# Two-part weights for the last branch and output blocks of a two-layer encoder, and bias loads issued ahead of weight loads

## The chip, the cores and the metric

The kernel runs on all 8 cores of one Trainium2 chip. Each core computes the 128 rows of the output that are its own, from a window of 1024 rows that ends with them; every core reads all the weights. The time is the device time in microseconds of the slowest core.

## What is computed

Two layers, each one pre-normed sub-layer with two attention branches, on 1024 rows of width 1024, all in float32:

```python
for l in range(DEPTH):                                   # 2
    h = rmsnorm(x, norm_g[l])
    qa, ka, va, za, qb, kb, vb, zb, ga, gb = split(h @ w_in[l])
    ya = chunked_relbias_attention(qa, ka, va, rel_bias[l])   # 8 heads, 9 chunks of 64 keys
    ya = (ya * silu(za)) @ w_a_out[l]
    yb = sliding_window_sink_gqa(rope(qb), rope(kb), vb, sinks[l])
    yb = (yb * silu(zb)) @ w_b_out[l]
    merged = sigmoid(ga) * ya + sigmoid(gb) * yb
    x = x + merged @ w_out[l]
return rmsnorm(x, final_g)
```

## The kernel before

**Tiling.** A core holds its rows as tiles of 128. Layer one (l = 0) works on the five last tiles, layer two (l = 1) on the last one, tile 7. Weights come as blocks of 128 output columns, `[128, 8, 128]` in float32 (512 KB), numbered 0 to 57 (`NW` = 58 a layer) in the order of use, and each has a slot of SBUF (`slot`): eight slots of `w_raw`, four each of `wx_raw`, `wo_raw` and `wy_raw`. "ab" blocks hold both branch projections, "out" blocks the output projection. `used(n)` is what a load into a slot waits for: the work on the block that had it.

**Two forms of a product.** A block is either used whole, as float32 on TensorE (`whole_pair`), or in two parts: a high part (the block rounded to the narrower fp32r type; on ScalarE or GpSimd, `split_hi`) and a low part (the block less its high part; on VectorE or GpSimd, `split_lo`), with three products for each slice of 128 of the contraction:

```python
def mm3(dst, stat, mov, first, last):
    pe.matmul(dst, stat[0], mov[0], start=first, stop=False)
    pe.matmul(dst, stat[0], mov[1], start=False, stop=False)
    return pe.matmul(dst, stat[1], mov[0], start=False, stop=last)
```

In layer two, `whole(n)` holds for the query, z, gate, "ab" and "out" blocks. They go two at a time, 256 columns, 8 slices a pair (4 for one branch of an "ab" pair).

**Steps.** Attention runs in steps (`steps(l)` on each engine). In layer two step s does the scores of unit s, a filling piece of a projection, the transposes of unit s - 2, the values product of unit s - 3 (`av`, which waits until the y of the unit before has been added up), and VectorE's additions of y of unit s - 4 (`y_add`). Units 0 to 7 are mixer A (one head each), 8 to 11 mixer B. Fillings are the keys at steps -1 to 2, the pair kB, vB at 3, qB at 4 and 5, and z and gate pairs at 6 to 15. Each engine takes its instructions in the written order: one that waits holds all behind it.

**Bias.** Each mixer-A head has a bias table of 320 KB in one of two buffers. GpSimd adds the chunk corners (`corners`) and then writes the bias plus pad row of a unit (`with_pad`, which counts `bm_done`); VectorE's row maximum (`maxes`) needs it, and the next unit's scores need that maximum. SyncE loads head h when the last unit of head h - 2 has its pad row, in its step behind that step's weight loads `LOAD_AT`; weight loads of a step wait for the piece that used the slot.

**Block 12 of layer one** (kB) is loaded with block 13 when step 25's piece is done; ScalarE makes both high parts at the end of step 26; GpSimd makes 12's low part at step 26, VectorE 13's at step 27; the piece that uses both fills step 28.

**The tail.** After the steps, TensorE runs 8 branch products in `BRANCH_ORDER` (c = column group of 256, branch), four transpose pairs of the merged row (`merge_transposes`) and the output rows (`out_row`, f = 0 to 3). VectorE gates each branch product (two instructions, then an addition) and counts `mm_done`. ScalarE copies the transposed merged row (`mg`). Product (c, br) for c >= 2 waits until (c - 2, br) is gated, since they share a bank of PSUM. The four last output blocks take the slots of the last four gate blocks and are loaded after them.

Of the kernel before, what the change touches and what calls it, by code (L numbers as in the profile page):

```python
# [8 lines left out]
F32 = mybir.dt.float32  # L9
# [276 lines left out]
for n, s in ((6, 3), (8, 6), (9, 9), (7, 13), (10, 15), (11, 18), (12, 26), (13, 26), (14, 29), (15, 31), (16, 35), (17, 36),  # L286
             (18, 41), (19, 42), (20, 46), (21, 47), (22, 49), (23, 50), (24, 52), (25, 53), (26, 56), (27, 58), (28, 60)):
    SPLIT_AT[0].setdefault(s, []).append(n)
# [9 lines left out]

def whole(n):

    return n >= NW and BLOCKS[1][n - NW][0] not in ("vA", "kA", "kB", "vB")


for n in range(BEFORE1, LATE1):
    if whole(n):
        continue
# [18 lines left out]
LOAD_AT[1][12] += range(OUT1, OUT1 + 4)  # L325
# [22 lines left out]
def build(nc, x, positions, norm_g, weights, rel_bias, sinks, final_g, rope_freq, pad, out):  # L348
    ctx = ExitStack()
    with ctx:  # L350
# [8 lines left out]
        def wait(eng, s, value):  # L359
            if value > 0:  # L360
# [13 lines left out]
        wx_raw = at("wx_raw", [P, 4, KC, P], F32, 156)  # L374
        xt = at("xt", [P, ST, D], F32, 156)
# [29 lines left out]
              None]  # L405
        mg = [[at("mg0_hi", [P, KC, NB], F32R, 40), at("mg0_lo", [P, KC, NB], F32R, 88)],
              at("mg1", [P, KC, P], F32, 144)]
        gate = [at(f"gate{i}", [P, NB], F32, 188 + 2.5 * i) for i in range(2)]
        merged = [at("merged0", [P, NB], F32, 193), at("merged1", [P, NB], F32, 60)]
        y1, z_row, merged_row = [h_f[0][:, :, i * P:i * P + P] for i in (0, 1, 3)]  # L410
        gate_row = [h_f[1][:, :, i * P:i * P + P] for i in (1, 2)]
# [57 lines left out]
        def hi_engine(n):  # L469
            return "act" if n <= 1 or n in IN_A or n in OUT0_LATE or (n >= BEFORE1 and n % 2) else "pool"  # L470

        def lo_engine(n):
            return "dve" if n <= 1 or n == W[0, "vB", 0] or (n >= BEFORE1 and n % 2) else "pool"

        SPLIT_ORDER = [*range(EARLY), *(n for s in sorted(SPLIT_AT[0]) for n in SPLIT_AT[0][s]),
                       *(n for n in range(LATE0, BEFORE1) if not whole(n))] + [n for s in sorted(SPLIT_AT[1]) for n in SPLIT_AT[1][s]]
        NTH = {n: i for i, n in enumerate(SPLIT_ORDER)}
# [12 lines left out]

        def w_side(n, count, k):

            s = slot(n)
            if s < SLOTS:
# [13 lines left out]
        def w_parts(n):  # L508

            s = slot(n)  # L510
            if s < SLOTS:
# [123 lines left out]
        def o_psum(l, f):  # L635
            return acc[:, ((0, 1, 6, 7, 5, 4, 6, 7, 5, 4), (6, 7, 0, 1))[l][f], :]
# [21 lines left out]
        def _(sp):  # L658
# [1236 lines left out]
```

## Time and profile before

| | before |
|---|---|
| median of the 3 runs shown | 771.95 us |
| lowest and highest of them | 736.61 and 803.59 us |
| the profiled execution's own time | 736.7 us |
| its span, slowest core (all cores 733.3 to 734.9) | 734.9 us |
| granted TensorE clock, mean by core | 0.997 to 0.999 |
| busy: TensorE, VectorE, ScalarE, GpSimd | 722.9, 373.9, 280.3, 360.3 us |

The page tells one execution on the slowest core. A matmul's end is modelled, and starts follow each other faster than durations; the distance of two starts is therefore the price of a matmul. "Idle" in square brackets is the time that the engine stood before an instruction, with what released it.

### The profile page before, as it was taken

The page shows a single profiled execution, that of the slowest core. Times are in us where ns is not written, and L with a number is a line of the kernel's source. Part 1 is how long each engine was busy: PE and PEld are TensorE (multiplying, and loading weights), DVE is VectorE, ACT ScalarE, POOL GpSimd, SP SyncE. Part 2 cuts the span into 40 slices and gives each one's busy share as a digit, 9 for nine tenths or more (in the row PEclk, how much of TensorE's full clock was granted, in tenths as well). Part 3 has the DMA queues.
Part 4 walks back from the last instruction along what each step waited for, and adds up shares of the span by engine and source line. Part 5 has one row for each costly group of instructions (what it writes and reads, how often), then busy time and mean ns, then how long its engine had stood idle before and what let it go on. Part 6 is the DMA issues. An engine that isn't in the chain of part 4 may idle for free.

```text
span 734.9 us, 12422 instructions; the slowest of 8 cores (733.3 to 734.9 us)
## 1 busy us (share of the span) xinstructions
PE 722.9 (98%) x4804; PEld 691.4 (94%) x4804; DVE 373.9 (51%) x901; ACT 280.3 (38%) x671; POOL 360.3 (49%) x333
## 2 busy tenths in 40 slices
PE   9999999999999999999999999999999999999996
PEld 7999999999999999999999999998888899978885
DVE  4954776675878877679311111112156335563332
ACT  5544765665555554444010101101322324443301
POOL 2535786564778358779455450760891025331000
PEclk9999999999999999999999999999999999999999
DMA  8433216211131041111222210425634045496770
GB/s 246 150 114 120 93 47 162 76 47 58 51 85 51 33 144 58 58 60 58 87 66 78 87 58 29 130 71 159 197 103 150 1 137 175 150 313 235 257 256 30
DMA packets 26076, 82.32 MB, mean 112 GB/s; under 512 B 3969, under 2 KB 4865, under 8 KB 26018
## 3 DMA queue, kind: packets, MB, share of 16 engines
q1 hardware_dynamic: 25874, 81.29, 35.2%
q8 instruction: 39, 0.64, 0.4%
q10 hardware_dynamic: 144, 0.23, 0.1%
q14 instruction: 19, 0.16, 0.1%
HBM read 79.76 MB, written 5.82 MB: 116 GB/s over the span
## 4 chain that ended last, share of the span: by engine, by line
PE 89%; DVE 5%; issue 3%; ACT 2%; POOL 1%; POOLq 0%; DVEq 0%; ACTq 0%
PE acc L924 21%; PE acc L925 21%; PE acc L926 21%; PE acc L985 6%; PE acc L965 3%; PE acc L1065 3%; PE acc L1052 2%; PE acc L1236 2%; PE acc L1249 2%; PE acc L937 2%; PE acc L1027 2%; PE acc L1028 1%; DVE pt L1689 1%; PE acc L1040 1%; PE acc L1156 1%
## 5 line engine op out<-in xcount | busy, mean ns | idle before, releaser
L924 PE MATMUL acc<-hTb,w_hi 128*128 128x320 f32 x576 | 178.8, 310 | 0.0
L926 PE MATMUL acc<-hTb,w_lo 128*128 128x320 f32 x576 | 178.0, 309 | 0.0
L925 PE MATMUL acc<-hTb,w_hi 128*128 128x320 f32 x576 | 178.0, 309 | 0.0
L798 POOL TENSOR_TENSOR w_lo<-w_raw,w_hi 128x1024 fp32r<-128x1024 f32 x59 | 146.4, 2481 | 8.8 <-ACT w_hi L1281 4.4
L792 POOL TENSOR_SCALAR w_hi<-w_raw 128x1024 fp32r<-128x1024 f32 x52 | 57.2, 1100 | 121.0 <-DMA w_raw<-weights 121.0
L925 PEld LDWEIGHTS acc<-hTb,w_hi 128*128 128x128 f32 x576 | 108.2, 188 | 0.0
L924 PEld LDWEIGHTS acc<-hTb,w_hi 128*128 128x128 f32 x576 | 108.2, 188 | 0.0
L926 PEld LDWEIGHTS acc<-hTb,w_lo 128*128 128x128 f32 x576 | 108.1, 188 | 0.0
L872 POOL TENSOR_SCALAR s<-s,small 128x640 f32<-128x640 f32 (+1 forms) x48 | 37.6, 783 | 77.6 <-DVE small L1677 77.5
L856 POOL TENSOR_TENSOR bm<-bias,pad_f 128x640 f32<-128x640 f32 (+1 forms) x48 | 74.0, 1544 | 0.9
L924 PE MATMUL acc<-w_hi,hTb 128*128 128x256 f32 (+1 forms) x216 | 66.6, 308 | 0.0
L926 PE MATMUL acc<-w_hi,hTb 128*128 128x256 f32 (+1 forms) x216 | 65.4, 303 | 0.0
L925 PE MATMUL acc<-w_lo,hTb 128*128 128x256 f32 (+1 forms) x216 | 65.3, 302 | 0.0
L1370 ACT ACTIVATE s<-s,small 128x640 f32<-128x640 f32 (+1 forms) x48 | 39.0, 812 | 66.0 <-DVE small L1661 65.9
L1689 DVE TENSOR_TENSOR pt<-acc,pt 128x384 fp32r<-128x384 f32 (+2 forms) x88 | 41.0, 504 | 32.9 <-ACT pt L1387 32.7
L1798 DVE SCALAR_TENSOR_TENSOR merged<-gate,acc 128x640 f32<-128x640 f32 x8 | 6.6, 822 | 100.2 <-PE acc L926 100.2
L1387 ACT ACTIVATE pt<-acc 128x384 fp32r<-128x384 f32 (+2 forms) x88 | 35.4, 450 | 31.5 <-PE acc L1052 31.2
L926 PEld LDWEIGHTS acc<-w_hi,hTb 128*128 128x128 f32 x216 | 41.2, 191 | 1.6
L925 PEld LDWEIGHTS acc<-w_lo,hTb 128*128 128x128 f32 x216 | 41.2, 191 | 1.4
L924 PEld LDWEIGHTS acc<-w_hi,hTb 128*128 128x128 f32 x216 | 41.2, 191 | 1.4
L1450 ACT ACTIVATE gate<-acc 128x640 f32<-128x640 f32 x16 | 11.3, 704 | 78.0 <-PE acc L926 78.0
L1661 DVE CUSTOM_DVE_ANT_0 s<-acc,bm 128x640 f32<-128x640 f32 (+1 forms) x48 | 38.1, 794 | 5.4 <-PE acc L1028 3.2
(230 smaller groups left out, 1564.3 us busy)
## 6 DMA issues: line engine op xcount, KB each, us to landing
w_raw<-weights SPq DMA_DIRECT2D x94, 512.0 KB, 4.5
wy_raw<-weights SPq DMA_DIRECT2D x12, 512.0 KB, 6.8
bias<-bias_dram SPq DMA_DIRECT2D x16, 320.0 KB, 4.6
xt<-x SPq DMA_DIRECT2D x8, 512.0 KB, 13.0
wo_raw<-weights SPq DMA_DIRECT2D x6, 512.0 KB, 8.2
bias_dram<-ext_dram SPq DMA_DIRECT2D x1, 2560.0 KB
xr<-x SPq DMA_DIRECT2D x5, 512.0 KB, 9.5
wx_raw<-weights SPq DMA_DIRECT2D x4, 512.0 KB, 9.4
```

Source lines behind the costliest of these rows:

```text
L792: pool.tensor_scalar(hi, raw, 1.0, 1.0, ALU.mult, ALU.mult).then_inc(hi_pool, 1)
L798: pool.tensor_tensor(lo, raw, hi.bitcast(F32), ALU.subtract).then_inc(lo_pool, 1)
L856: pool.tensor_tensor(bm_of(t)[:, 0:w], bias[head(t) % BIAS_BUFS][:, SW - w:SW], pad_f[:, k0:k0 + w], ALU.add).then_inc(bm_done, 1)
L872: pool.tensor_scalar(s, s, rinv[:, i, 0:1], 1.0, ALU.mult, ALU.mult).then_inc(pr_done, 1)
L924: pe.matmul(dst, stat[0], mov[0], start=first, stop=False)
L925: pe.matmul(dst, stat[0], mov[1], start=False, stop=False)
L926: return pe.matmul(dst, stat[1], mov[0], start=False, stop=last)
L985: mm = pe.matmul(bank(n)[:, 0:256], h7[:, k, :], whole_pair(x.blocks[0], k), start=k == 0, stop=k == KC - 1)
L1370: act.activation(s, s, ACT.Exp, bias=nmax[:, i, 0:1], scale=-1.0, accum_out=esum[:, i, 0:1]).then_inc(ex_done, 1)
L1387: act.activation(dst, src, copy).then_inc(ph_done, 1)
L1661: dve.tensor_tensor_reduce(s_of(t)[:, 0:w], scores_psum(t), bm_of(t)[:, 0:w], -SCALE, 3e38, ALU.add, ALU.min, nmax[:, i, 0:1]).then_inc(mx ...
L1689: dve.tensor_tensor(lo, src, hi.bitcast(F32), ALU.subtract).then_inc(pl_done, 1)
```

## The change

- "ab" blocks 4 to 7 (c = 2, 3) and all eight "out" blocks of layer two are used in two parts. High parts are made by ScalarE, low parts by VectorE in place of the raw block. The high parts have new places (`hi_place`), each with something to wait for (`hi_free`).
- Out blocks 0 to 3 are split at the ends of steps 12 to 15, one in each. The other eight (`TAIL_SPLITS`) are split after the steps: ScalarE makes all eight high parts before its first merge copy; VectorE makes the four "ab" low parts before its first gating, then one "out" low part ahead of each of c = 1, 2, 3 and the last at the end.
- What stands against them is in two parts too: y (`gated_row_hi`, `gated_row_lo`, 8 blocks of 128 x 128, a step after their gating) and the merged row (`merged_lo`, four).
- Out blocks 0 to 3 are loaded first in step 11, not last in step 12. The first output row has four blocks (512 columns).
- In layer two, a step's bias load comes ahead of its weight loads.
- Block 12 of layer one is split at step 25, not 26.

```diff
-for n, s in ((6, 3), ..., (12, 26), (13, 26), ...
+for n, s in ((6, 3), ..., (12, 25), (13, 26), ...
...
+PARTED = W[1, "ab", 4]
+PARTED_AT = {OUT1 + i: 12 + i for i in range(4)}
+TAIL_SPLITS = (*range(PARTED, PARTED + 4), *range(OUT1 + 4, OUT1 + 8))
...
-LOAD_AT[1][12] += range(OUT1, OUT1 + 4)
+LOAD_AT[1][11] = [*range(OUT1, OUT1 + 4), *LOAD_AT[1][11]]
...
+GATED1_AT = {s + 1: some for s, some in GATE_AT[1].items()}
...
+        def hi_free(eng, n):
+            if n < PARTED:
+                return
+            i = (n - PARTED) // 2
+            if i < 2:
+                eng.wait_ge(qk_done, OF_LAYER[1][FIRST_B[1]].g)
+            elif i < 5:
+                eng.wait_ge(pj_done, KV1 + 1)
+            else:
+                eng.wait_ge(av_done, END[1])
...
             def steps(l):
                 for s in range(STEP0[l], STEPS[l]):
+                    for h in range(HEADS + BIAS_BUFS, 2 * HEADS) if l else ():
+                        former = last_of_head(h - BIAS_BUFS)
+                        if former.i == s + 1:
+                            sp.wait_ge(bm_done, bm_no(former))
+                            load_bias(h)
                     for n in LOAD_AT[l].get(s, ()):
                         load(n)
...
                 if c >= 2:
-                    pe.wait_ge(mg_h, KC + c - 1)
+                    pe.wait_ge(mg_l, KC + c - 1)
...
+                if c >= 2:
+                    pe.wait_ge(*split_done(n))
+                    pe.wait_ge(*split_done(n + 1))
+                    pe.wait_ge(yg_l, 2 * HP + 4 * br + 4)
+                    pe.wait_ge(mm_done, 3 * (KC + c - 2) + br + 1)
...
+                for k in range(4 * br, 4 * br + 4):
+                    if c < 2:
+                        mm = pe.matmul(branch_psum(c, br), y1[:, k, :], whole_pair(n, k), start=k == 4 * br, stop=k == 4 * br + 3)
+                    else:
+                        mm = mm3(branch_psum(c, br), [v[:, k, :] for v in yg[1]], w_side(n, 2, k), k == 4 * br, k == 4 * br + 3)
...
             merge_transposes(2)
-            out_row(0, range(4))
+            out_row(0, 4, acc[:, 6, :], range(4))
             merge_transposes(3)
-            out_row(0, range(4, KC)).then_inc(o_done, 1)
-            for f in range(1, 4):
-                out_row(f, range(KC)).then_inc(o_done, 1)
+            out_row(0, 4, acc[:, 6, :], range(4, KC)).then_inc(o_done, 1)
+            out_row(4, 2, acc[:, 7, :], range(KC)).then_inc(o_done, 1)
+            pe.wait_ge(mm_done, 3 * (KC + 4))
+            out_row(6, 2, acc[:, 0, :], range(KC)).then_inc(o_done, 1)
...
+            def gated_row_hi(b):
+                act.wait_ge(zy_done, 2 * HP + b + 1)
+                act.activation(yg[1][0][:, b, :], y1[:, b, :], copy).then_inc(yg_h, 1)
...
+            for n in TAIL_SPLITS:
+                split_hi(n)
             for c in range(4):
                 act.wait_ge(mt_ps, c + 1)
...
+            def gated_row_lo(b):
+                dve.wait_ge(yg_h, 2 * HP + b + 1)
+                dve.tensor_tensor(yg[1][1][:, b, :], y1[:, b, :], yg[1][0][:, b, :].bitcast(F32), ALU.subtract).then_inc(yg_l, 1)
...
+            def merged_lo(c):
+                cols = slice(2 * c, 2 * c + 2)
+                dve.wait_ge(mg_h, KC + c + 1)
+                dve.scalar_tensor_tensor(out=mg[1][1][:, cols, :], in0=merge_psum(c).rearrange("p (k s) -> p k s", k=2), scalar=0.5,
+                                         in1=mg[1][0][:, cols, :].bitcast(F32), op0=ALU.mult, op1=ALU.subtract).then_inc(mg_l, 1)
+
+            for n in TAIL_SPLITS[:4]:
+                split_lo(n)
             dve.wait_ge(g2_out, len(G2))
             for c in range(4):
                 cols = slice(2 * c, 2 * c + 2)
+                if c == 3:
+                    merged_lo(0)
+                if c:
+                    split_lo(TAIL_SPLITS[c + 3])
                 for br in range(2):
...
+            for c in range(1, 4):
+                merged_lo(c)
+            split_lo(TAIL_SPLITS[7])
```

## Rows read from the trace of the kernel before

**Rows 1.** The page, part 1: engine, busy us (share of the span) x instructions.
```profile
PE 722.9 (98%) x4804; PEld 691.4 (94%) x4804; DVE 373.9 (51%) x901; ACT 280.3 (38%) x671; POOL 360.3 (49%) x333
```

**Rows 2.** What TensorE waited for, whole span: us in total, times, longest.
```profile
PE acc L1027 <- DVE small L1661: 1.4, 1, 1.4
PE acc L924 <- issue: 1.0, 1, 1.0
```

**Rows 3.** Timeline of GpSimd, steps 4 to 6 of layer two: start, us, what, [idle].
```profile
650.07 0.45 POOL L849 TENSOR_TENSOR bias<-bias,corner 128x128 f32<-128x128 f32 x1 [10.22 <-DMA bias<-bias_dram]
650.60 1.55 POOL L856 TENSOR_TENSOR bm<-bias,pad_f 128x640 f32<-128x640 f32 x1
652.12 0.80 POOL L872 TENSOR_SCALAR s<-s,small 128x640 f32<-128x640 f32 x1
```

**Rows 4.** Bias loads: head 14's issue on SyncE; landing times of all six.
```profile
639.46 0.38 SPq L684 DMA_DIRECT2D bias<-bias_dram  x1
...
DMA to landing us min/median/max: 4.5/6.2/13.9
```

**Rows 5.** Timeline of VectorE and TensorE at step 7 of layer two.
```profile
652.32 0.82 DVE L1661 CUSTOM_DVE_ANT_0 s<-acc,bm 128x640 f32<-128x640 f32 x1 [1.42 <-POOL bm L856]
...
653.20 0.44 PE L1027 MATMUL acc<-k,q_st 128*128 128x384 f32 x1 [1.37 <-DVE small L1661]
```

**Rows 6.** Steps 25 to 28 of layer one: weight landing, then ScalarE, VectorE, TensorE.
```profile
w_raw<-weights SPq DMA_DIRECT2D x2, 512.0 KB, 4.7
...
181.94 1.99 ACT L1281 ACTIVATE w_hi<-w_raw 128x1024 fp32r<-128x1024 f32 x2
...
183.96 2.58 DVE L1571 TENSOR_TENSOR w_lo<-w_raw,w_hi 128x1024 fp32r<-128x1024 f32 x1 [2.13 <-ACT w_hi L1281]
...
184.87 0.34 PE L1027 MATMUL acc<-k,q 128*128 128x384 f32 x1
...
186.65 0.35 PE L924 MATMUL acc<-w_hi,hTa 128*128 128x256 f32 x1 [1.02 <-issue]
```

**Rows 7.** Timeline of TensorE: products at 512 and 256 columns, and whole fp32 pairs.
```profile
582.93 0.39 PE L924 MATMUL acc<-w_hi,hTb 128*128 128x512 f32 x1
...
583.61 0.39 PE L924 MATMUL acc<-w_hi,hTb 128*128 128x512 f32 x1
...
632.87 0.28 PE L924 MATMUL acc<-w_hi,hTb 128*128 128x256 f32 x1
632.99 0.28 PE L925 MATMUL acc<-w_lo,hTb 128*128 128x256 f32 x1
...
697.01 3.62 PE L985 MATMUL acc<-w_raw,h 128*128 128x256 f32 x16
700.46 7.07 PE L1249 MATMUL acc<-w_raw,h_f 128*128 128x256 f32 x32
```

**Rows 8.** Durations in ns, min/median/max: VectorE's low parts, then ScalarE's high parts.
```profile
L1571 DVE TENSOR_TENSOR w_lo<-w_raw,w_hi x5: 1215/1478/2582, 9.2 to 620.9; 128x1024 fp32r<-128x1024 f32 x5
...
L1281 ACT ACTIVATE w_hi<-w_raw x12: 1043/1051/1066, 8.0 to 619.8; 128x1024 fp32r<-128x1024 f32 x12
```

**Rows 9.** Busy time by stretch: PE, PEld, DVE, ACT, POOL, granted clock, DMA share, GB/s.
```profile
684.20:715.00 30.80, 30.80 (x155) 27.17 (x154) 9.99 (x27) 5.01 (x15) 0.72 (x2) 1.00 0.79 268
690.00:692.00 2.00, 2.00 (x11) 1.74 (x10) 1.13 (x3) 0.22 (x1) 0.00 (x0) 1.00 0.15 35
```

**Rows 10.** Timeline of ScalarE, VectorE and TensorE at step 13 of layer two.
```profile
689.84 0.38 ACT L1391 ACTIVATE h_f<-acc 64x256 f32<-64x256 f32 x1
...
690.30 0.89 DVE L1698 TENSOR_TENSOR h_f<-acc,h_f 64x256 f32<-64x256 f32 x2
...
693.00 0.36 PE L1072 MATMUL acc<-ptb,vs 128*128 128x256 f32 x1
```

**Rows 11.** Timeline of TensorE: the last products.
```profile
722.07 7.07 PE L1236 MATMUL acc<-w_raw,mg 128*128 128x256 f32 x32
```

**Rows 12.** Weight loads issued at 701 to 702: count, KB, median us to landing.
```profile
w_raw<-weights SPq DMA_DIRECT2D x1, 512.0 KB, 12.8
```

More of the change, by code:

```diff
@@ L296 @@
 BEFORE1 = W[1, "kA", 2]
+PARTED = W[1, "ab", 4]
+PARTED_AT = {OUT1 + i: 12 + i for i in range(4)}
+TAIL_SPLITS = (*range(PARTED, PARTED + 4), *range(OUT1 + 4, OUT1 + 8))
 def whole(n):
-    return n >= NW and BLOCKS[1][n - NW][0] not in ("vA", "kA", "kB", "vB")
-for n in range(BEFORE1, LATE1):
-    if whole(n):
+    return NW <= n < PARTED and BLOCKS[1][n - NW][0] not in ("vA", "kA", "kB", "vB")
+for n in range(BEFORE1, OUT1 + 4):
+    if whole(n) or n in TAIL_SPLITS:
+        continue
+    if n >= PARTED:
+        SPLIT_AT[1].setdefault(PARTED_AT[n], []).append(n)
         continue
@@ L731, in steps @@
                         bias_rows(2, HEADS, DEPTH * HEADS)
-                    for h in range(l * HEADS + BIAS_BUFS, (l + 1) * HEADS):
+                    for h in () if l else range(BIAS_BUFS, HEADS):
                         former = last_of_head(h - BIAS_BUFS)
@@ L1225, in merge_transposes, with out_row @@
                 mm.then_inc(mt_ps, 1)
-            def out_row(f, chunks):
-                n = OUT1 + 2 * O_UNITS[1][f][0]
+            def out_row(first, blocks, ps, chunks):
+                n = OUT1 + first
                 if chunks[0] == 0:
-                    pe.wait_ge(*landed(n))
-                    pe.wait_ge(*landed(n + 1))
-                    if f >= 2:
-                        pe.wait_ge(mm_done, 3 * (KC + 4))
+                    for i in range(blocks):
+                        pe.wait_ge(*split_done(n + i))
                 for k in chunks:
-                    pe.wait_ge(mg_h, KC + k // 2 + 1)
-                    mm = pe.matmul(o_psum(1, f)[:, 0:256], mg[1][:, k, :], whole_pair(n, k), start=k == 0, stop=k == KC - 1)
+                    if first == 0:
+                        pe.wait_ge(mg_l, KC + k // 2 + 1)
+                    mm = mm3(ps[:, 0:P * blocks], [v[:, k, :] for v in mg[1]], w_side(n, blocks, k), k == 0, k == KC - 1)
                 return mm
@@ L1280, in split_hi @@
                     act.wait_ge(*landed(n))
+                    hi_free(act, n)
                     act.activation(hi, raw, copy).then_inc(hi_act, 1)
@@ L1415, in steps @@
                             staged_hi(n)
-                    for n in SPLIT_AT[l].get(s, ()):
-                        split_hi(n)
                     if l == 0:
+                        for n in SPLIT_AT[l].get(s, ()):
+                            split_hi(n)
                         for b in GATED_AT.get(s, ()):
@@ L1421, in steps @@
                             gated_hi(b)
+                    else:
+                        for b in GATED1_AT.get(s, ()):
+                            gated_row_hi(b)
+                        for n in SPLIT_AT[l].get(s, ()):
+                            split_hi(n)
             act.wait_ge(no_sq, 1)
@@ L1745, in steps @@
                     if l == 1:
+                        for b in GATED1_AT.get(s, ()):
+                            gated_row_lo(b)
                         for n in SPLIT_AT[l].get(s, ()):
```

58 lines of the change are left out of this document (41 added, 17 removed).

## The prediction, made before the changed kernel was run

> **What bounds the kernel now.** I read the page first: TensorE is busy for 722.9 us of a 734.9 us span [rows 1]. The reader is to see that other engines can only cost time where they make TensorE wait. So the second view is the list of what TensorE waited for. The change touches two of its lines: 1.4 us on a row maximum of VectorE, and 1.0 us with no releaser shown [rows 2]. The chain of waits also holds a piece of some 10 us called "issue"; the timeline of GpSimd shows it as one wait of 10.22 us for a bias table [rows 3]. It is no 10 us of TensorE: that engine worked on projections meanwhile, and only the last 1.4 us reach it. The third view is the timeline of the last 50 us, engine by engine: TensorE has no gap there beyond 0.2 us, VectorE and ScalarE idle for two thirds and more. Whatever the change adds on them is free only where it is not in front of something TensorE needs. All times below are those of the trace before.
>
> **Bias loads first.** The bias of head 14 is issued at 639.46 [rows 4], behind six weight loads of step 3 that wait for the key/value piece. GpSimd adds its corner at 650.07 and its pad row at 650.60; VectorE's maximum follows at 652.32 after 1.42 us of waiting, and TensorE's scores at 653.20 after 1.37 us [rows 3, 5]. After the change this load waits only for the mask of unit 4, which GpSimd has written some six us before step 3's loads go out, and the quickest of these loads landed in 4.5 us [rows 4]. The next one (head 15) goes ahead of step 4's two loads instead of between them and step 5's; it is due when GpSimd has multiplied unit 5, which stands at 652.12 [rows 3] after the removed wait, and after it before the pad row of unit 7: about 650.1, and behind the same six loads as head 14 before it would land at about 649.7. TensorE has no other wait until the tail, so all of it stays: **-1.4**. The bounds are 0 (head 15 is late instead) and -1.4.
>
> **Block 12 split at step 25.** TensorE starts the first layer's key/value piece with a 1.02 us gap at 186.65, just when VectorE's low part of block 13 has ended: 183.96 and 2.58 us [rows 6]. ScalarE now does both high parts in a row, 181.94 to 183.93, and GpSimd's low part runs beside VectorE's. Block 12 is issued at about 173.5 and takes 4.7 us, so at step 25 ScalarE stands until 178.2, ends at 179.3, and its next exponentials come 2.7 us late. GpSimd stands too: it takes its low part from 179.3 to 181.7, before the pad row of unit 27 (1.55 us, as at 650.60 [rows 3]), which ends at 183.3. Unit 27's maximum ends at 184.2 then, and TensorE's next scores need it at 184.87 [rows 6]. Block 13's low part follows it and ends at about 185.7 without a neighbour on GpSimd, 186.8 with one. I take **-0.9**; the bounds are -1.0 and +1.0 (pad row and maximum each a little later).
>
> **Arithmetic of TensorE.** A whole fp32 pair of blocks takes 3.45 us for 8 contraction slices, from the starts at 697.01 and 700.46, or 0.431 a slice. In parts a slice is three products: 0.12 us each at 256 columns (0.36), and 0.68 for three at 512, from 582.93 to 583.61, which serve two pairs [rows 7]. Branches c = 2, 3 have 16 slices of 256 columns: 16 x 0.071 = 1.14. The first four output blocks have 8 slices at 512 columns in place of 16: 8 x (0.862 - 0.68) = 1.46. The last four have 16 slices at 256: 1.14. Together **-3.7**. The Trainium skill ("FP8 and Floating Point Precision", TensorE Precision Notes) has a true FP32 product take four passes. By it three passes would cost three quarters, and the sum would be a quarter of 48 x 0.431 = 20.7 us, -5.2 where the rows give -3.7; the rows have 0.12 and not 0.108, and I go by them.
>
> **What is added.** ScalarE gets 12 high parts of 1.05 us, VectorE 12 low parts, whose shortest took 1.215 and whose median 1.478 [rows 8]; and each 8 small copies of y (about 0.28) and, on VectorE, four of the merged row (0.42). GpSimd is busy for 0.72 of the 30.8 us from 684.2 [rows 9], so I take 1.22. The Trainium skill ("GPSIMD Engine Reference", Specifications) says that GpSimd contends with VectorE instructions that have two SBUF inputs. The trace agrees: the one of 2.58 us had GpSimd's beside it; by this rule too the tail's are the short ones.
>
> Step 12: ScalarE is free at 690.22 [rows 10], copies y and ends block out 0's high part at 691.55; VectorE's low part ends at 692.8. Behind it on VectorE stand the two additions of y of unit 9 (0.89 us, now at 690.30), which TensorE's values product of unit 10 needs. It starts at 693.00 now [rows 10] and then at 693.75: **+0.75**. Step 13 repeats this with out 1: high part 694.75 to 695.8, low part to 697.1, additions to 697.95, and the product of unit 11, due at 697.4, waits: **+0.65**. Steps 14 and 15 hold no such product; there VectorE just falls behind, and ends out 3 at 704.7 and its y parts at 705.2.
>
> Then VectorE takes the four low parts of the branch blocks, 4.9 us, before it gates c = 0. ScalarE, from 704.0, stays ahead of it. The first gating so ends at 710.55. Branch (2, 0) needs it; TensorE, 1.4 late, is there at 708.75: **+1.8**. The loop goes on with one low part ahead of each c: c = 1 done at 713.9, c = 2 at 716.4, merged low part 0 at 716.85, out 6 at 718.1, c = 3 at 719.4, and only then merged low part 1 at 719.85. TensorE does branches (2, 0) to (3, 1) and the transposes from 710.55 to 717.1 and slices 0 and 1 of the first output row to 718.5. Slice 2 needs merged low part 1: **+1.35**. The rest follows without a gap: 2.75 + 0.2, then 2.9 + 2.9, to 730.0, where the last product now ends at 729.14 (722.07 and 7.07, [rows 11]). The last additions and roots are as before.
>
> Loads: output blocks 0 to 3 go out at about 681 instead of 690, since all that they wait for is the values product of the last mixer-A unit. The queue was partly idle at 690 to 692 [rows 9], so the last block, which now is issued at 701 and takes 12.8 us [rows 12], lands not later than 713.8 and by my count of 17 loads at 1.68 us at about 711.3. ScalarE's last high part is over at 712.4, and the first merge copy behind it is wanted at 716.4. So no load sets the end.
>
> **Sum.** -1.4 - 0.9 - 3.7 + 0.75 + 0.65 + 1.8 + 1.35 = -1.45, say -1.4. Of the span of 734.9 that leaves 733.5. The execution's own time was 736.7, so the forecast is 735.3 us. The three runs shown lie at 736.61, 771.95 and 803.59; the profiled one stands by the lowest, 4.6% under their median. My number is for an execution like it; -0.2% of the median would be 770.5.
>
> **Rivals.**
> 1. The forecast, VectorE's queue gives back most of what TensorE saves: 735.3. Chance 0.55. Its own range is 732 to 738.
> 2. The low parts hide. If the additions of y come in time and the gatings do not stand behind four low parts in effect, the +4.55 goes: 736.7 - 6.0 = 730.7. For it speaks VectorE's idle two thirds; against it the order, in which each low part stands ahead of what TensorE wants. Chance 0.15.
> 3. The low parts cost their median of 1.478 us [rows 8]. About ten of them lie one after another on the line that ends at merged low part 1: 10 x 0.26 = 2.6, hence 737.9, slower than before by 1.2. Chance 0.14.
> 4. Loads decide: ScalarE has the eight tail high parts, in the order of landing, ahead of the first merge copy. That copy is wanted at 716.4, so the last block may land until 715.3. Each us beyond goes on to the end; from 716.7 on the kernel is slower than before, and if the queue is as slow for the 17 loads as it was for the 3.5 MB around head 14's bias (10.6 us from its issue to GpSimd's start), the last lands near 719: 739. Against it: 713.8 now with nine of them issued later. Chance 0.08.
> 5. The bias change doesn't do what it says: head 15 lands as late as now and TensorE waits for unit 7 instead. The 1.4 is gone: 736.7. Chance 0.08.
>
> **Range.** Between 2 and 4 all lies in 730.7 to 739. As the same program took 771.95 in the middle run shown, the time may be told at that level as well; the range therefore reaches from 730 to 775, with the forecast's own 732 to 738 beside it. About 2% is what a measurement of this kernel can tell from no change, that is 15 us, and no case comes near it: same 0.93; slower 0.04, for a backlog much beyond rival 4 or an effect in first-layer steps that I did not see; faster 0.03.
>
> **What would show it.** GpSimd's wait of 10 us for a bias is gone, and TensorE's 1.4 us at step 7 too. The key/value piece starts near 185.6 with at most 0.3 us of gap. Branch slices of c = 2 come every 0.36 us. TensorE waits for VectorE at steps 13 and 14 (about 0.7 each), before branch (2, 0) (1.8) and in the first output row (1.35). VectorE is busy almost without a gap from 690 to 720. I am wrong if TensorE has no such waits, if its waits name loads, if low parts take other than 1.2 us there, or if its last product, less the 2.3 us gained before step 8, is off 727.7 by over 2 us.

## The result, and the profile after

Both kernels ran in turn on one chip, 21 executions each. Three executions of the kernel before, and some of most kernels below, ran longer, with cores at a lower granted clock: the ratios leave them out, and in two of the batches below, where most were so, medians near 752 us are held against before's of the same batch, together with the spans of the single cores that kept their clock (a mean of 0.9965 or more).

| | before | after |
|---|---|---|
| median | 736.62 us | 735.21 us |
| ratio after/before, 95% interval | | 0.9979 [0.997, 0.9988] |
| span of the profiled execution, slowest core | 734.9 us (core 7) | 733.2 us (core 2) |
| spans of all cores in it | 733.3 to 734.9 | 730.8 to 733.2 |

The change gained 1.4 us, less than a measurement of this kernel calls faster (2%). The page of the changed kernel, part 1, stands against [rows 1]. TensorE is busy for 2.5 us less with 24 products more, VectorE for 18.5 and ScalarE for 13.7 us more:

```profile
PE 720.4 (98%) x4828; PEld 688.8 (94%) x4828; DVE 392.4 (54%) x925; ACT 294.0 (40%) x691; POOL 359.8 (49%) x333
```

What TensorE waited for, core 2 (us in total, times, longest), of the lines that answer to [rows 2]:

```profile
PE acc L1309 <- issue: 0.8, 1, 0.8
PE acc L980 <- issue: 0.6, 1, 0.6
PE acc L1128 <- DVE h_f L1773: 0.6, 1, 0.6
```

The 1.4 us at step 7 are gone. L980 is layer one's key/value piece, whose gap of 1.0 has become 0.6 here. L1128 is the values product at step 13, which now waits for the additions of y. L1309 is the first branch product; its wait was in no step of the prediction.

**Steps 4 to 7 of layer two.** GpSimd and VectorE on core 2, against [rows 3] and [rows 5]:

```profile
648.38 0.45 POOL L905 TENSOR_TENSOR bias<-bias,corner 128x128 f32<-128x128 f32 x1
648.91 1.54 POOL L912 TENSOR_TENSOR bm<-bias,pad_f 128x640 f32<-128x640 f32 x1
...
651.41 0.81 DVE L1736 CUSTOM_DVE_ANT_0 s<-acc,bm 128x640 f32<-128x640 f32 x1
```

No instruction has an idle time in brackets: the wait of 10.22 us for head 14's bias is gone, and on this core nothing took its place. On other cores GpSimd still stands for a bias table there, by 2.0 us at most, and TensorE for none of them.

**Block 12.** Steps 25 to 28 of layer one on core 2, against [rows 6]:

```profile
178.64 1.06 ACT L1345 ACTIVATE w_hi<-w_raw 128x1024 fp32r<-128x1024 f32 x1 [2.26 <-DMA w_raw<-weights]
...
179.78 2.40 POOL L854 TENSOR_TENSOR w_lo<-w_raw,w_hi 128x1024 fp32r<-128x1024 f32 x1 [5.11 <-ACT w_hi L1345]
...
182.14 1.57 POOL L912 TENSOR_TENSOR bm<-bias,pad_f 128x640 f32<-128x640 f32 x1
...
183.89 0.83 DVE L1736 CUSTOM_DVE_ANT_0 s<-acc,bm 128x640 f32<-128x640 f32 x1 [1.57 <-POOL bm L912]
...
184.46 1.56 POOL L912 TENSOR_TENSOR bm<-bias,pad_f 128x640 f32<-128x640 f32 x1
...
184.64 2.47 DVE L1646 TENSOR_TENSOR w_lo<-w_raw,w_hi 128x1024 fp32r<-128x1024 f32 x1
...
187.20 0.36 PE L980 MATMUL acc<-w_hi,hTa 128*128 128x256 f32 x1 [0.61 <-issue]
```

Read it down: ScalarE stands for the block, GpSimd for ScalarE, the pad row and the maximum come late, and block 13's low part starts only at 184.64. It takes 2.47 us, not 1.2, since GpSimd already has its next pad row (184.46) beside it. So the gap depends on when block 12 lands: ScalarE's high part began 1.26 us after the maximum of that step on core 7 (175.81, 177.07), 1.89 on core 2 and 2.35 on core 5 (175.84, 178.19), and the gaps are 0, 0.61 and 1.08. On cores 0 to 7 the gaps are 0.3, 0.5, 0.6, 0, 0, 1.1, 0.6 and 0, where before all eight had 1.0; the mean is 0.4.

**The tail.** TensorE on core 2, against [rows 10] and [rows 7]; the idle time stands in brackets:

```profile
692.90 0.35 PE L1128 MATMUL acc<-ptb,vs 128*128 128x256 f32 x1 [0.58 <-DVE h_f L1773]
...
701.67 7.14 PE L1309 MATMUL acc<-w_raw,h_f 128*128 128x256 f32 x32 [0.82 <-issue]
709.02 0.36 PE L980 MATMUL acc<-wr_hi,y_hi 128*128 128x256 f32 x1 [0.20 <-DVE h_f L1932]
...
709.45 0.28 PE L980 MATMUL acc<-wr_hi,y_hi 128*128 128x256 f32 x1
709.56 0.28 PE L981 MATMUL acc<-wy_lo,y_hi 128*128 128x256 f32 x1
...
716.17 0.40 PE L980 MATMUL acc<-hTb,mg_hi 128*128 128x512 f32 x1
...
717.15 0.50 PE L980 MATMUL acc<-hTb,mg_hi 128*128 128x512 f32 x1
```

VectorE on the same core, where the instructions that TensorE waits for stand behind low parts (L1646). L1773 adds up y, L1932 gates:

```profile
690.61 1.23 DVE L1646 TENSOR_TENSOR wx_lo<-wx_raw,hTb 128x1024 fp32r<-128x1024 f32 x1 [0.65 <-ACT hTb L1345]
691.86 0.89 DVE L1773 TENSOR_TENSOR h_f<-acc,h_f 64x256 f32<-64x256 f32 x2
...
699.32 1.23 DVE L1646 TENSOR_TENSOR wx_lo<-wx_raw,hTb 128x1024 fp32r<-128x1024 f32 x1 [0.66 <-ACT hTb L1345]
700.58 0.89 DVE L1773 TENSOR_TENSOR h_f<-acc,h_f 64x256 f32<-64x256 f32 x2
...
703.79 4.62 DVE L1646 TENSOR_TENSOR wy_lo<-wy_raw,wr_hi 128x1024 fp32r<-128x1024 f32 x4
708.45 0.75 DVE L1932 SCALAR_TENSOR_TENSOR h_f<-h_f,acc 128x256 f32<-128x256 f32 x2
...
716.68 0.75 DVE L1918 SCALAR_TENSOR_TENSOR mg_lo<-acc,mg_hi 128x256 fp32r<-128x256 f32 x2
```

To add all this up I divide the tail at six starts on TensorE, the values products of units 8, 9, 10 and 11 (V8 to V11), the first branch product (B0) and branch (2, 0) (B2), and let it end with the last product. At the full clock the cores agree within 0.03 us in every stretch of both kernels, so these distances are the sharpest measure here. "Without waits" is the row before up to B0; from B0 on it is the two stretches of the run with both edits below, in which TensorE waits for nothing. Those two are together 3.74 us shorter than before: the saved arithmetic.

| us | V8-V9 | V9-V10 | V10-V11 | V11-B0 | B0-B2 | B2-end | sum |
|---|---|---|---|---|---|---|---|
| before | 3.91 | 3.91 | 3.59 | 3.88 | 6.91 | 21.77 | 43.95 |
| without waits | 3.91 | 3.91 | 3.59 | 3.88 | 6.72 | 18.22 | 40.23 |
| after | 3.91 | 4.73 | 4.02 | 4.76 | 7.34 | 18.52 | 43.27 |
| waits, measured | 0 | 0.82 | 0.43 | 0.88 | 0.62 | 0.30 | 3.05 |
| waits, predicted | 0 | 0.75 | 0.65 | 0 | 1.80 | 1.35 | 4.55 |

The tail became 0.68 us shorter, where the prediction had it 0.85 longer (-3.7 + 4.55).

### The profile page after: what moved, and what is told of

Read it like the earlier page. It is cut to its first block, busy times and chain, and to the rows that moved or that the text cites. A ratio compares the mean times of both kernels' runs of the same rounds, so it can differ in the third digit from the quotient of the medians.

```text
span 733.2 us, 12524 instructions; the slowest of 8 cores (730.8 to 733.2 us)
## 1 busy us (share of the span) xinstructions
PE 720.4 (98%) x4828; PEld 688.8 (94%) x4828; DVE 392.4 (54%) x925; ACT 294.0 (40%) x691; POOL 359.8 (49%) x333
## 4 chain that ended last, share of the span: by engine, by line
PE 88%; DVE 7%; ACT 2%; issue 2%; POOL 0%; POOLq 0%; ACTq 0%; DVEq 0%
PE acc L980 21%; PE acc L982 21%; PE acc L981 21%; PE acc L1041 7%; PE acc L1121 3%; PE acc L1108 3%; PE acc L1021 2%; PE acc L1083 2%; PE acc L1084 2%; PE acc L993 1%; PE acc L1096 1%; DVE pt L1764 1%; PE acc L1212 1%; PE acc L1128 1%; ACT pt L1451 1%
## 5 line engine op out<-in xcount | busy, mean ns | idle before, releaser
L980 PE MATMUL acc<-hTb,w_hi 128*128 128x320 f32 x576 | 178.8, 310 | 0.0
L980 PEld LDWEIGHTS acc<-hTb,w_hi 128*128 128x128 f32 x576 | 108.2, 188 | 0.0
L980 PE MATMUL acc<-w_hi,hTb 128*128 128x256 f32 (+1 forms) x216 | 66.6, 308 | 0.0
L980 PEld LDWEIGHTS acc<-w_hi,hTb 128*128 128x128 f32 x216 | 41.2, 191 | 1.4
```

## The experiments

### One part at a time

Four kernels ran together on a second chip. Of the kernel before, 50 cores kept their clock there, with a mean span of 734.48 us; these are the "undisturbed cores" in what follows.

The bias loads alone, on the kernel before (the loop of `SyncE` ahead of the weight loads, its old place kept for layer one):

```diff
+                    for h in range(HEADS + BIAS_BUFS, 2 * HEADS) if l else ():
+                        former = last_of_head(h - BIAS_BUFS)
+                        if former.i == s + 1:
+                            sp.wait_ge(bm_done, bm_no(former))
+                            load_bias(h)
                     for n in LOAD_AT[l].get(s, ()):
```

> The kernel before with one part of the change: layer two's bias loads go ahead of the weight loads of their step. Theory A, the working on record: TensorE's wait of 1.37 us before the scores of step 7 goes and all of it stays, 1.4 us less. Theory B, after comparing cores: in the trace of before that wait stood on three of eight cores only (1.4, 0.6 and 0.5 us), so on most cores nothing is gained and the slowest of eight gains 0 to 0.6 us. Both expect GpSimd's wait of 7 to 10 us for head 14's bias to be gone on every core. A rival of both: head 15, now behind six weight loads, is late in turn and TensorE waits at the scores of unit 7: no gain or a loss.

Measured: 752.26 us against 752.5, and 734.42 against 734.48 as the mean of the undisturbed cores: 0.06 less. With standard deviations of 0.75 us and some 45 cores on each side, such a difference of means is known to about 0.3 us. The wait at step 7 was gone on all eight cores, the gap of 1.0 in layer one was on all eight. The mechanism holds and the 1.4 us do not: in the trace of before that wait stood on three cores only (1.4 on core 7, 0.6 on core 4, 0.5 on core 1). Core 7 happened to be the slowest of that execution.

Block 12 alone:

```diff
-(11, 18), (12, 26), (13, 26)
+(11, 18), (12, 25), (13, 26)
```

> The kernel before with one part of the change: block 12 of layer one is split at step 25 instead of 26. Theory A, on record: the 1.02 us gap before the key/value piece shrinks to about 0.1 us, 0.9 us less. Theory B: the gap depends on when the block lands on a core (ScalarE's high part ended between 178.1 and 179.7 in the trace of the changed kernel, and the gap was 0 to 1.1 us), about 0.4 us on average and 0.6 to 1.1 on the slowest, so the slowest of eight gains 0 to 0.5 us.

Measured: 752.19 against 752.5; undisturbed cores 733.70 in the mean, 0.8 below before, but spread wider (standard deviation 1.02 us instead of 0.75). The gaps on cores 0 to 7 were 0, 1.2, 0.2, 0.6, 0, 0.9, 0.8 and 0, in the mean 0.46, or 0.6 less than before. A core gains 0.8 on average by its span, the slowest of eight less, since one of them nearly always keeps its gap.

All the rest of the change without these two:

```diff
+SPLIT_ORDER += TAIL_SPLITS
 ...
-LOAD_AT[1][12] += range(OUT1, OUT1 + 4)
+LOAD_AT[1][11] = [*range(OUT1, OUT1 + 4), *LOAD_AT[1][11]]
```

> The changed kernel without those two parts: bias loads behind the weight loads again, block 12 at step 26; only the two-part blocks of the tail and the earlier loads of output blocks are left. Theory A, on record: 3.7 us less of products and 4.55 us of new waits, 0.9 us slower than before. Theory B: the new waits are 0.58 and 0.4 (steps 13 and 14), 0.82 ahead of the first branch, 0.2 before branch (2, 0) and about 0.4 in the first output row, 2.4 us, so 1.0 to 1.4 us faster than before. If B holds this part carries most of the gain of the whole.

Measured: 751.69 against 752.5, undisturbed cores 0.9 lower. On those cores the six stretches are those of the changed kernel to 0.03 us (sum 43.27). So the other two parts don't act on the tail, and by these stretches it gains 0.7 by itself.

The tail with its low parts nearly free:

```diff
-return hi_place(n)(0, count)[:, :, k, :], lo_place(n)[:, 0:count, k, :]
+return hi_place(n)(0, count)[:, :, k, :], hi_place(n)(0, count)[:, :, k, :]
+if n >= PARTED:
+    raw, hi, lo = [v[:, 0:1, 0:64] for v in (raw, hi, lo)]
```

> The changed kernel with VectorE's twelve low parts of the tail's blocks cut from 1024 columns to 64; TensorE takes the high part in place of the low part, in products of the same shape and number. This leaves the low parts of these weights out of the result. All waits, ScalarE's high parts and all loads stay. If VectorE's queue gives back the savings (theories A and B), its waits at steps 13 and 14 fall by about 1 us each low part, so to nothing, and with them the 0.82, 0.2 and 0.4: 2.0 to 2.4 us less than the changed kernel, near 733. If ScalarE's high parts or loads set those waits (rival), it stays within 0.5 us of the changed kernel.

Measured: 749.09 against 752.5, undisturbed cores 4.3 below before. The stretches are 3.91, 3.91, 3.58, 4.04, 6.79, 18.22, sum 40.45. With VectorE's low parts nearly gone every wait but 0.16 us at B0 goes too, and what is left is 3.5 us below before: that is the saving in arithmetic less this one wait, shown apart. One core of this execution (core 4) had a last stretch of 20.18, and its rows show what the rival on loads had described. Timeline of ScalarE, then TensorE, core 4:

```profile
708.11 1.06 ACT L1345 ACTIVATE hTb<-w_raw 128x1024 fp32r<-128x1024 f32 x1 [3.00 <-DMA w_raw<-weights]
...
711.58 2.12 ACT L1345 ACTIVATE wf_hi<-w_raw 128x1024 fp32r<-128x1024 f32 x2 [1.17 <-DMA w_raw<-weights]
713.61 0.64 ACT L1551 ACTIVATE mg_hi<-acc 128x256 fp32r<-128x256 f32 x2
...
714.58 0.41 PE L1280 MATMUL acc<-ident,h_f 128*128 128x128 f32 x2 [1.35 <-DVE mg_lo L1920]
```

The last block's high part ends at 713.7 and the first merge copy stands behind it. In the changed kernel, on core 2, the last high part ended at 711.36 and ScalarE then stood 1.0 us for TensorE. On the eight cores this slack was between 2.1 us and nothing (core 0), yet their last stretches agree within 0.03, so loads cost nothing there, with no slack to spare on some cores.

### Whose queue: work away from VectorE, or another order on it

Four kernels ran together on a third chip, against 752.34 of before. First the low parts of out blocks to GpSimd:

```diff
-return "dve" if n <= 1 or n >= PARTED or ... else "pool"
+return "dve" if n <= 1 or (n >= PARTED and not OUT1 <= n < OUT1 + 4) or ... else "pool"
```

> The changed kernel with the low parts of output blocks 0 to 3 (steps 12 to 15) on GpSimd instead of VectorE; GpSimd has nothing else there and they are needed only some 15 us later. If these low parts in front of the additions of y cost TensorE its time between steps 12 and the first branch (2.13 us in the traces: 17.09 us from the first product of step 12 to the first branch in place of 14.96), that stretch goes back to 15.0 and the kernel is about 2 us faster than the changed one. Rival: the stretch is longer because of ScalarE's high parts or of weights landing late: then it stays at 16 to 17.

The edit moved less than I meant: the rest of the line keeps every other block on VectorE, so only out 0 and out 2 went. Measured: 752.0; stretches 3.91, 3.91, 4.26, 3.77, 8.33, and 18.5 or 20.4 (for that see below); with 18.5 the sum is 42.7, 0.6 below the changed kernel. The wait at V10 (out 0) is gone, as is the one at B0 (out 2); that at V11 (out 1, still on VectorE) stays. And 1.0 us of it comes back at B2. Timeline of VectorE, GpSimd and TensorE on core 0:

```profile
696.50 0.49 DVE L1793 TENSOR_TENSOR y_lo<-h_f,y_hi 128x128 fp32r<-128x128 f32 x2 [1.40 <-ACT y_hi L1463]
697.02 0.89 DVE L1773 TENSOR_TENSOR h_f<-acc,h_f 64x256 f32<-64x256 f32 x2
...
697.69 2.35 POOL L854 TENSOR_TENSOR wx_lo<-wx_raw,hTb 128x1024 fp32r<-128x1024 f32 x1 [5.77 <-ACT hTb L1345]
...
698.02 2.38 DVE L1783 TENSOR_TENSOR h_f<-h_f 128x128 f32<-128x128 f32 x2
...
702.12 4.62 DVE L1646 TENSOR_TENSOR wy_lo<-wy_raw,wr_hi 128x1024 fp32r<-128x1024 f32 x4
706.77 0.75 DVE L1932 SCALAR_TENSOR_TENSOR h_f<-h_f,acc 128x256 f32<-128x256 f32 x2
...
707.34 0.39 PE L980 MATMUL acc<-wr_hi,y_hi 128*128 128x256 f32 x1 [1.14 <-DVE h_f L1932]
```

TensorE comes earlier to branch (2, 0) and meets the same four low parts ahead of the first gating. Of the wait that went, 1.0 us only moved.

To tell apart which out block makes the wait at B0, only out 2 was moved:

```diff
+return "dve" if n <= 1 or (n >= PARTED and not n == OUT1 + 2) or ... else "pool"
```

> The changed kernel with a single low part, that of output block 2 (step 14), moved to GpSimd. TensorE's wait of 0.82 us ahead of the first branch has no releaser in the profile. If it is the wait for unit 11's y additions, which stand behind this low part on VectorE, it goes (to under 0.2 us), and the waits at steps 13 and 14 stay as they are (0.58 and about 0.3). Rival: it is the landing of the branch weights: it stays at 0.8.

Measured: 752.57; 3.91, 4.73, 4.02, 3.77, 8.33, 20.41. V11-B0 falls from 4.76 to 3.77, below the 3.88 of before, while V10 and V11 keep their waits. All of it comes back at B2 (8.33 for 7.34), so this edit alone gains nothing. It settles the wait that the prediction lacked: the first branch product waits for the additions of y of unit 11 (line 1273, `pe.wait_ge(y_done, END[1])`), and they stand behind out 2's low part (699.32, then 700.58, in the rows of VectorE above).

Then the order alone: two low parts ahead of the first gating instead of four, the others where they are wanted. The lines below are the first of the edit; out 4 to 7 and the merged low parts move too, as the expectation says.

```diff
-for n in TAIL_SPLITS[:4]:
+for n in TAIL_SPLITS[:2]:
     split_lo(n)
 ...
+    if c == 1:
+        split_lo(TAIL_SPLITS[2])
+        split_lo(TAIL_SPLITS[3])
```

> The changed kernel with VectorE's order after the steps changed: only two low parts ahead of the first gating, the other two ahead of c = 1, output block 4 ahead of c = 2, merged low parts 0 to 2 right after the gatings, output blocks 5, 6, 7 behind them. If order sets the waits, the stretch from the first branch to branch (2, 0) falls from 7.35 to 6.9 us and that from there to the last product from 18.5 to about 18.1; the 17.09 before it stays. About 0.9 us faster than the changed kernel. Rival: the first merge copy stands on ScalarE behind the last block's landing: no gain in the last stretch.

Measured: 750.99; 3.91, 4.73, 4.02, 4.75, 6.80 and 18.22 on the two cores that kept their clock, sum 42.43, 0.84 below the changed kernel. The last two stretches have lost their waits with VectorE's work unchanged: it was the order, not the amount.

Both edits together:

> Both of these together. If the two costs are apart from each other and VectorE's, 2.9 us faster than the changed kernel, near 0.6% faster than before. Rival: with TensorE 3 us earlier the last loads become the bound, since ScalarE has the high parts of all eight tail blocks ahead of its first merge copy; then cores with a slow queue show a wait ahead of the third transposes of up to 1.5 us and the gain of the slowest core is under 2.

Measured: 751.2; 3.91, 3.91, 4.26, 3.77, 6.72, 18.22 on cores 0 and 1, sum 40.78, which leaves 0.55 of the 3.05 us of waits, all of it out 1's (4.26 where 3.59 is due, less the 0.11 by which the next stretch is then shorter). From B0 on TensorE waits for nothing: these are the two stretches "without waits" of the table.

**A clock that fell.** On this chip many cores, mostly in pairs, ran their last 20 us at a granted clock of 0.81, between TensorE's levels of 1.2 and 2.4 GHz. Stretches of core 3 of the kernel with the new order (busy us of PE, PEld, DVE, ACT, POOL, then granted clock, DMA share, GB/s):

```profile
705.00:708.00 3.00, 3.00 (x21) 2.77 (x20) 2.69 (x4) 2.31 (x3) 0.00 (x0) 1.00 0.79 300
708.00:709.00 1.00, 1.00 (x10) 1.00 (x9) 1.00 (x3) 0.85 (x2) 0.00 (x0) 0.86 0.02 8
709.00:712.00 3.00, 3.00 (x25) 3.00 (x24) 2.93 (x7) 1.17 (x2) 0.00 (x0) 0.81 0.00 0
```

TensorE was fully busy before and after the fall. A product then comes every 0.133 us instead of 0.12, and the last stretch takes 20.4 instead of 18.5 in the runs with out 0 and 2, or out 2 alone, on GpSimd: 1.9 us, more than the whole change gains. With the new order it takes 20.3 to 20.6 instead of 18.22. Such cores have a mean clock of 0.990 to 0.993 over the execution. Of the cores of these four kernels whose clock did not fall further they were 26 of 36, 10 of 24, 14 of 28 and 34 of 36 (out 0 and 2 on GpSimd; the new order; both; out 2 alone), and none of 38 in the kernel before on the same chip. With the tail alone on the second chip they were 6 of 42, with the changed kernel and the version below that runs GpSimd too, on two other chips, none. So it came with the new tail, on some chips only; what decides it is open.

### A version built from these

Three kernels ran together on a fourth chip, where before took 736.64. First the changed kernel itself, as a control:

> The changed kernel again, as a control beside the next ones on one chip. Some cores of the runs with a changed order of low parts had a granted clock of 0.81 from the branch products on, and their last stretch took 20.4 in place of 18.5 us. Theory P: that belongs to the chip or the moment; then this control shows it too, as often. Theory Q: it belongs to those kernels (a denser tail); then the control keeps a clock of 1.00 and 18.5 us in its last stretch on every undisturbed core, as in its trace before.

Measured: 735.47 us, ratio 0.9987 [0.9977, 0.9996]; the stretches sum to 43.27 on all cores, at the full clock. The undisturbed cores gained 1.5 us in the mean (732.39 against 733.88), yet the time only 1.17: the cores of the changed kernel lie further apart (standard deviation 0.96 us against 0.56), and the time is that of the slowest. The parts done alone gained 0.06, 0.8 and 0.9 on such cores, 1.8 in all, each known to 0.3 or 0.4 us, which the 1.5 agree with. By the gaps in the profiled executions it is 0.6 for block 12 (1.0 before, 0.4 after), and by the stretches 0.68 for the tail.

Then out 0 and out 1 on GpSimd, and out 2 and out 3 on VectorE but late, behind the first and second gating. Out 4 to 7, the merged low parts and ScalarE's last two high parts move too, beside these lines:

```diff
+return "pool" if n in (OUT1, OUT1 + 1) else "dve" if ...
+LATE_LOW = (OUT1 + 2, OUT1 + 3)
 ...
+if c in (1, 2):
+    split_lo(LATE_LOW[c - 1])
```

> The changed kernel with the low parts out of TensorE's way: output blocks 0 and 1 on GpSimd; 2 and 3 on VectorE only after the first and the second gating; merged low parts right behind the gatings; blocks 5, 6, 7 after them; on ScalarE the first merge copy goes ahead of the last two high parts. If VectorE's order is all that costs, the stretches are 15.0, 6.9 and 18.1 us (43.3 in the changed kernel, 40.0 to 40.4 here): 3 us less than the changed kernel, 4 to 4.5 less than before (0.6%). Rivals: GpSimd's low parts hold VectorE instructions with two SBUF inputs (one took 2.38 in place of 0.49 us beside one), which costs 0.3 to 1; the clock of 0.81 comes with the denser tail and takes 1.9 back.

Measured: 733.78 us, ratio 0.9961 [0.9948, 0.9975], better than both kernels. Stretches 3.91, 3.91, 3.59, 3.88, 8.13, 18.52: the waits at V10, V11 and B0 are gone, but the sum is 41.93 and not the 40.0 to 40.4 I had expected. TensorE and VectorE on core 5:

```profile
702.40 4.63 DVE L1653 TENSOR_TENSOR wy_lo<-wy_raw,wr_hi 128x1024 fp32r<-128x1024 f32 x4 [0.65 <-ACT wr_hi L1350]
707.07 0.75 DVE L1941 SCALAR_TENSOR_TENSOR h_f<-h_f,acc 128x256 f32<-128x256 f32 x2
...
707.63 0.36 PE L985 MATMUL acc<-wr_hi,y_hi 128*128 128x256 f32 x1 [1.06 <-DVE h_f L1941]
```

I had kept the four low parts in front of the first gating, and 1.1 us of idle time came back there, 1.41 by the table's measure (8.13 for 6.72), as in the runs before. The other 0.30 is the wait in the output row, which stayed.

The third tells what the earlier loads of the out blocks are worth: they go back to the end of step 12, and nothing else is changed from the changed kernel.

```diff
-LOAD_AT[1][11] = [*range(OUT1, OUT1 + 4), *LOAD_AT[1][11]]
+LOAD_AT[1][12] += range(OUT1, OUT1 + 4)
```

> The changed kernel with output blocks 0 to 3 loaded at the end of step 12 again, as before the change. In the trace of before they landed at 697.3 to 703; ScalarE and VectorE would now have to split them at steps 12 to 15, from 690. If the earlier loads carry those splits (what the prediction took as given), TensorE waits some 6 us or more in steps 13 and 14, behind ScalarE and VectorE, and the kernel is 4 to 8 us slower than before. Rival: the loads were moved for nothing, within 1 us of the changed kernel.

Measured: 744.49, ratio 1.0106 [1.0086, 1.0126]. V9-V10 takes 9.6 to 12.3 us, V10-V11 5.0 to 6.6, and the sum is 49.6 to 53.1. ScalarE stands for out 0 with its high part, and the copies and VectorE's additions behind it hold up unit 10. ScalarE and TensorE on core 0:

```profile
692.48 1.06 ACT L1345 ACTIVATE hTb<-wx_raw 128x1024 fp32r<-128x1024 f32 x1 [4.85 <-DMA wx_raw<-weights]
...
695.86 0.55 PE L1128 MATMUL acc<-ptb,vs 128*128 128x256 f32 x1 [5.54 <-DVE h_f L1773]
```

The granted clock follows; core 0, columns as above:

```profile
690.00:693.00 3.00, 0.33 (x3) 0.08 (x1) 0.00 (x0) 0.52 (x1) 0.00 (x0) 1.00 1.02 393
693.00:696.00 3.00, 0.14 (x1) 0.17 (x2) 2.33 (x4) 1.08 (x3) 0.00 (x0) 0.84 1.09 322
696.00:705.00 9.00, 9.00 (x31) 7.54 (x32) 3.03 (x8) 3.51 (x7) 0.00 (x0) 0.67 0.87 220
705.00:708.00 3.00, 2.00 (x10) 1.48 (x9) 2.75 (x6) 1.57 (x5) 0.00 (x0) 1.00 0.71 274
```

After some 5 us in which TensorE had next to nothing to do, the clock is down, and 31 products fill 9 us. The early loads of the change are thus its one part that must not be missing.

Last, both cures at once: the version with GpSimd, and on VectorE only two low parts ahead of the first gating.

> The changed kernel with both cures together: the low parts of out 0 and out 1 on GpSimd as in the run before this arrangement, and on VectorE only two of the four branch-block low parts ahead of the first gating, the other two behind it, then out 2 and out 3 in a row ahead of the third gating, and the last four one by one between the merged row's low parts. Theory that each wait is what VectorE's queue holds ahead of the thing TensorE wants: in the arrangement with only the first cure the four low parts ended at 707.07 and TensorE waited 1.1 us for the first gating; with two of them it is over by about 705.6, ahead of the 706.57 at which TensorE is there, so the stretch from the first branch to branch (2, 0) falls from 8.13 to 7.07, and the first output row, whose low parts now come in time, gives back up to 0.3 (18.52 to 18.22 us). Sum from unit 8's values product 40.5 to 40.9 us instead of 41.93, time 1.0 to 1.4 us under that arrangement, 0.994 to 0.996 of the kernel before. Rival, ScalarE sets it and not VectorE: the high parts of the branch blocks end at 705.2 whatever VectorE does, the low parts follow them, and the wait of about 1 us stays (sum 41.9). Second rival, the backlog only moves: out 2 and out 3 then come after 711.6, TensorE waits in the first output row (the last stretch grows to 19.3 or more) and the sum is as before within 0.3.

Measured: 742.18 against 745.89, ratio 0.9956 [0.994, 0.9972]. This ran on the second chip at another time, and both kernels had mean granted clocks of 0.975 to 0.991 on all cores (the profiled execution 0.81 in many stretches from 660 to 712 us). The stretches can't be held against the table at that clock, 44.87 to 43.07 in sum. What can be read is the list of waits: on all eight cores no wait of TensorE for the gating, for the additions of y or for a low part of a weight is left in the tail; cores 5 and 6 have 0.2 us on a low part of the merged row. But TensorE took 7.9 to 8.2 us there from the first branch to branch (2, 0) where 6.8 are due at the full clock, and a wait of 1.1 us can vanish in that alone. So this run doesn't settle the second cure for this version. What speaks for it is the run with both edits above: on its cores at the full clock two low parts ahead of the first gating left no wait at B2 (6.72). The ratio can't be told from the 0.9961 of the version before.

## Why the prediction came out as it did

The time came out at 735.21 for 735.3 by luck: two errors of 1.5 us cancelled, and most terms of the sum were off. Ahead of the tail the prediction had -2.3, and the medians give -1.41 + 0.68 = -0.73. In the tail it had +0.85, and -0.68 was measured.

- **Bias, -1.4.** The step "TensorE has no other wait until the tail, so all of it stays" followed core 7 alone. The chain of events was right (the wait gone, head 15 not late, so rival 5 is out), but the term was mis-sized: 0.06 us on the mean core when done alone. Its bound of 0 was the better value, for a reason that I had not named: only one core had the wait in full.
- **Block 12, -0.9.** ScalarE, GpSimd, pad row and maximum came late as written. The step that failed is the low part of block 13 "at about 185.7 without a neighbour on GpSimd": it had one, took 2.47, and left 0 to 1.1 us of gap by core, 0.4 in the mean. A mean core gained 0.6 by the gaps and 0.8 by the spans with this part alone, the slowest of eight less.
- **Arithmetic, -3.7.** Held: products at 256 columns come every 0.12 us (709.45, 709.56 above), and with the low parts free the tail is 3.5 us shorter, with 0.16 of waits left in it; the two stretches without waits give 3.74. The Trainium skill ("FP8 and Floating Point Precision", TensorE Precision Notes) has a true FP32 product take four passes, and the prediction's estimate of -5.2 took each product in parts at one such pass. A whole slice's 0.431 us is indeed four times 0.108, but a product in parts took 0.12, and so the -5.2 is not borne out.
- **Prices on VectorE.** A low part alone took 1.23 for my 1.22, so rival 3 with its 1.48 is out; but four in a row took 4.62, 1.15 each, and a pair of gatings 0.75, not twice the 0.42 that one took before. VectorE was not "busy almost without a gap" from 690 to 720 either: on core 2 it was busy for 10.7 of the 15 us from 690, and for 12.8 of the 15 from 705. Out 0's low part (ended 691.84 on core 2, where unit 8's product starts 0.92 us earlier than on core 7 before; forecast 692.8) and the additions behind it came as forecast.
- **Steps 13 and 14, +0.75 and +0.65.** Measured 0.82 and 0.43. Mechanism and place as forecast; with out 0 out of the way the second was 0.67 (4.26 for 3.59).
- **"Steps 14 and 15 hold no such product."** This is the step that missed. No product of a unit waits there, but the first branch product does, for the additions of unit 11 behind out 2's low part: 0.88 us, shown by moving out 2 alone.
- **Branch (2, 0), +1.8.** Measured 0.62. TensorE had already lost 0.88 for the missed reason and came 0.6 later than forecast. VectorE began the four low parts 0.5 sooner and took 0.3 less for them, so the first of the two gatings at 708.45 ended at 708.87, or 709.79 with the 0.92 between the cores, where 710.55 was forecast. With out 2 alone moved, and so without the missed wait, this one was 1.6 (8.33 for 6.72).
- **Output row, +1.35.** Measured 0.30, at slice 2 (716.17 to 717.15 is 0.98 where 0.68 is due) as forecast. Mis-sized: VectorE's round of a low part, a pair of gatings and an addition took 2.26, 2.26 and 2.59 us (708.45, 710.71, 712.97, 715.56), and the working had 2.5 to 3.0.
- **Rival 2** (the low parts hide) is out, since 3.05 of the 3.74 us went into waits. **Rival 4** (loads) did not decide in the changed kernel, though some cores had no slack left; one core of the run with free low parts showed its mechanism, 2.0 us (20.18 for 18.22).

The new waits were forecast at 4.55 and came to 3.05. The missed wait of 0.88 made the next one smaller, as the run with out 2 alone moved shows: waits in a row on the same two queues share one backlog.

## What to carry to other kernels

When a second engine gets work in the shadow of a full one, list every wait of the full engine up to the end of the kernel, those between two phases too, and read for each what stands in front of its releaser in that queue. The order there decided 0.84 us here with the amount of work unchanged. A wait on the profile's slowest core is worth only what it has over the next slowest, so read the same line on all cores before pricing it; and a change that makes cores differ more gives the slowest less than the mean.

## What the hardware showed that I had not expected

- GpSimd's low part of 2.35 us beside VectorE's pair of small products with two SBUF inputs stretched that pair from 0.49 to 2.38 us (698.02 in the run with GpSimd), and it ended 0.36 after GpSimd (700.40 and 700.04). The additions just before it (697.02), which have one input from PSUM, kept their 0.89, though only their last 0.2 us lay beside it. Block 13's low part in layer one (184.64, 2.47 us) likewise ended 1.09 after GpSimd's pad row (187.11 and 186.02), close to its whole time of 1.2. So in these two places the neighbour cost nearly all of its own remaining time, not a share. The Trainium skill ("SBUF — State Buffer", Who interferes with whom) says that whoever issues first holds the shared ports for its whole instruction and the other fully blocks; the traces agree.
- The granted clock fell to 0.81 late in the kernel, on core 3 above under a fully busy TensorE, on two chips and not on two others. On the third chip it did so with the new tail and never with the old one. On the second chip, at the last run, its profiled execution had it too, and both kernels had mean clocks below 0.992. In the last stretch it cost 1.9 us. The Trainium skill ("TensorE: Matmul & The Clock Gate", Part 1) names a peak-current limiter with a level of 13/16, that is 0.81, for a whole die; the level agrees with these rows, but here single pairs of cores fell while others of their die stayed at 1.00, and on the other two chips most executions had means of 0.997 and more on all eight cores, all multiplying.
- After about 5 us with TensorE nearly idle the clock was down (0.84, then a mean of 0.67 over 9 us in which it was busy throughout) and back at 1.00 at 705. Beside that wait of 5.5 us in the list, core 0 lost 7.6 us in all over the changed kernel (sum 50.84 against 43.27); the rest is slower products and the waits after it.
